# Two fused transformer layers on one Trainium2 core: an extra buffer for expert weights out of the descriptor ring, and another order of the first two expert blocks

**Trace summary.** How to read it: one execution, slowest core, us unless ns; L and a number is a source line. 1 busy time by engine, 2 the same in 40 slices (tenths; PEclk the granted TensorE clock), 3 DMA queues, 4 the chain that set the end, 5 groups by cost and what they waited for, 6 DMA issues and landing times.

```text
span 2057.6 us, 23256 instructions
## 1 busy us (share of the span) xinstructions
PE 1983.6 (96%) x9524; PEld 1409.8 (69%) x9524; DVE 1004.9 (49%) x1599; ACT 746.5 (36%) x1283; POOL 221.3 (11%) x271
## 2 busy tenths in 40 slices
PE   7999999999999999999999999999999998898888
PEld 6877788888888888887888776678886332233223
DVE  4376533445766642568888738664434211111113
ACT  5353332234444431456555533662333111111111
POOL 2000000002000000202111113110011221111110
PEclk9999999999999999999999999999999999999999
DMA  7231222243222242323333221112387999999998
GB/s 267 103 123 62 82 83 82 103 153 124 103 103 95 90 143 103 133 84 108 128 118 104 85 103 62 43 65 99 106 323 300 418 410 422 422 425 422 423 425 340
DMA packets 60602, 379.89 MB, mean 185 GB/s; under 512 B 13240, under 2 KB 13496, under 8 KB 28624
## 3 DMA queue, kind: packets, MB, share of 16 engines
q1 hardware_dynamic: 42336, 339.23, 42.7%
q0 software_dynamic: 17584, 38.09, 5.3%
q10 hardware_dynamic: 576, 1.09, 0.2%
HBM read 377.80 MB, written 27.89 MB: 197 GB/s over the span
## 4 chain that ended last, share of the span: by engine, by line
PE 77%; DMA 13%; DVE 6%; ACT 2%; POOL 1%; issue 1%; SPq 0%; DVEq 0%; ACTq 0%
PE PS L523 18%; PE PS L525 18%; PE PS L524 18%; DMA AR<-in_wexp 12%; PE PS L1290 7%; PE PS L984 3%; PE PS L1318 3%; DMA AR<-x2d 1%; PE PS L889 1%; DVE AR L1720 1%; PE PS L1036 1%; PE PS L1066 1%; POOL AR L2841 1%; DVE rf L1346 1%; PE PS L1054 1%
## 5 line engine op out<-in xcount | busy, mean ns | idle before, releaser
L523 PE MATMUL PS<-rf,rf 128*128 128x512 f32 (+1 forms) x1944 | 751.9, 387 | 5.4 <-DVE rf L1346 5.4
L525 PE MATMUL PS<-rf,rf 128*128 128x512 f32 (+1 forms) x1944 | 740.8, 381 | 0.0
L524 PE MATMUL PS<-rf,rf 128*128 128x512 f32 (+1 forms) x1944 | 740.5, 381 | 0.0
L1346 DVE TENSOR_TENSOR rf<-AR,rf 128x1024 fp32r<-128x1024 f32 (+1 forms) x228 | 286.0, 1260 | 334.4 <-ACT rf L2277 334.4
L523 PEld LDWEIGHTS PS<-rf,rf 128*128 128x128 f32 x1944 | 365.9, 188 | 81.7 <-DVE rf L1346 7.3
L525 PEld LDWEIGHTS PS<-rf,rf 128*128 128x128 f32 x1944 | 365.9, 188 | 70.9
L524 PEld LDWEIGHTS PS<-rf,rf 128*128 128x128 f32 x1944 | 366.2, 188 | 68.6 <-issue 1.2
L2277 ACT ACTIVATE rf<-AR 128x1024 fp32r<-128x1024 f32 (+1 forms) x228 | 245.3, 1084 | 257.4 <-PE PS L525 202.7
L1290 PE MATMUL PS<-AR 128*64 128x512 f32 x1024 | 264.9, 633 | 29.8 <-DMA AR<-in_wexp 29.8
L1290 PEld LDWEIGHTS PS<-AR 128*64 128x64 f32 x1024 | 81.3, 145 | 207.4 <-issue 159.4
L2219 DVE TENSOR_TENSOR AR<-AR,PS 128x256 f32<-128x256 f32 x31 | 13.1, 421 | 321.5 <-ACT AR L2830 321.5
(11 more groups left out here) (347 smaller groups left out, 1810.2 us busy)
## 6 DMA issues: line engine op xcount, KB each, us to landing
AR<-in_wpack SPq DMA_DIRECT2D x123, 1024.0 KB, 5.0
AR<-in_wexp SPq DMA_DIRECT2D x52, 2048.0 KB, 34.9
AR<-in_wexp SPq DMA_DIRECT2D x70, 1024.0 KB, 34.9
AR<-in_wexp SPq DMA_DIRECT2D x36, 512.0 KB, 8.8
AR<-acud POOLq DMA_DIRECT2D x16, 512.0 KB, 4.9
AR<-ya SPq DMA_DIRECT2D x4, 1024.0 KB, 7.8
bvec<-bv POOLq DMA_DIRECT2D x1, 2560.0 KB, 15.9
AR<-in_x SPq DMA_DIRECT2D x4, 512.0 KB, 7.7
```

Of the source, the lines that this page charges most:

```text
L523: e.i.matmul(o, ws[0], xs[0], start=start, stop=False)
L524: e.i.matmul(o, ws[0], xs[1], start=False, stop=False)
L525: return e.i.matmul(o, ws[1], xs[0], start=False, stop=stop)
L1346: e.i.tensor_tensor(rounded(p.place + p.width, p.width), src, rounded(p.place, p.width).bitcast(F32), ALU.subtract).then_inc(*tick("w_lo", ...
```

**Old kernel.**

| | us |
|---|---|
| three executions, median (lowest to highest) | 2058.34 (2056.51 to 2059.31) |
| the profiled execution | 2059.48 |
| its span, first to last instruction | 2057.6 |
| TensorE busy in the span (96%) | 1983.6 |
| VectorE busy (49%) | 1004.9 |
| ScalarE busy (36%) | 746.5 |
| GpSimd busy (11%) | 221.3 |
| mean granted TensorE clock | 0.988 of full |

**Computes.**

```python
h2 = rms_norm(x, norm2_g).reshape(b * s, d)          # 512 x 1024
g_sel = argmax(h2 @ w_rg + b_rg)                     # one of 8 groups
top_v, top_i = top_k(e_logits[g_sel], 2)             # 2 of the group's 8 experts
# each chosen expert e of 64, on the rows that chose it:
hid = jax.nn.silu(xb @ w_gate_e[e]) * (xb @ w_up_e[e])   # 1024 -> 256
y = hid @ w_down_e[e]                                    # 256 -> 1024
out = x + sum over a token's two experts of gate * y
```

**Patch.**

1. The program is built with a descriptor ring of 4096 bytes, and a new tensor EX of 3072 float32 columns takes 12288 bytes of each partition.
2. Expert 6's first 3072 gate/up columns are loaded into EX, right behind the last load for experts 0 to 5. The first 3072 columns of each later even expert up to 58 go where the even expert before it would have had them (`gate_cols`): expert 8's into the slot of expert 6, free after block 0's gate/up, and so on. The last 1024 columns stay in the expert's own slot. So each even expert's load is one of 3072 columns and one of 1024.
3. SyncE's order: in blocks 3 to 5 the first half of the odd expert alone waits for `gu_half`; behind `gu` follow the even expert's last 1024 columns, the odd expert's second half and the first 3072 columns of the next even expert. From block 7 on a block's own 3072 columns come behind its `gu` wait. Each block's down weights still follow its gate/up weights. For the last two blocks the odd expert's load goes first, and the even one's waits one block longer.
4. TensorE: block 1's gate/up products come ahead of block 0's turning of HS and down products, and block 2's rows are turned between these two. VectorE's and ScalarE's orders follow; from block 2 on the order is the old one. An even expert's products wait for the first load at k = 0 and for the rest at k = 6.

```diff
+        EX = ctx.enter_context(nc.sbuf_tensor("EX", [128, 3072], F32))
...
+        def gate_cols(n, lo, hi):
+
+            o = GUs[n % 6]
+            if n % 2 == 0 and 6 <= n < 60 and lo < 3072:
+                if n == 6:
+                    return EX[:, lo:hi]
+                o = GUs[(n - 2) % 6]
+            return area(o + lo, hi - lo)
...
-                        e.wait_ge(*at(f"gu{n % 6}", n))
+                        if j == 0 and 6 <= n < 60:
+                            e.wait_ge(*at(f"gx{blk % 4}", n))
+                            if k == 6:
+                                e.wait_ge(*at(f"gu{n % 6}", n))
+                        else:
+                            e.wait_ge(*at(f"gu{n % 6}", n))
...
+            gates(0)
+            first_scales()
+            weights()
+            turned_rows(1)
+            gates(1)
+            hidden(0)
+            turned_rows(2)
+            downs(0)
+            hidden(1)
+            downs(1)
+            for blk in range(2, NBLK):
+                if blk == END:
+                    overflow(e, tensor_more, before_end)
+                gates(blk)
+                if blk + 1 < NBLK:
+                    turned_rows(blk + 1)
+                hidden(blk)
+                downs(blk)
...
             downs_in(4)
-            for blk in range(NBLK):
+            e.wait_ge(*at("acc", ("so", 7)))
+            first_in(6)
+            for blk in range(3, END - 1):
                 n, m = 2 * blk, 2 * blk + 1
-                if blk < 3:
-                    continue
                 if blk < 6:
 
                     e.wait_ge(*at("acc", ("gu_half", blk - 3)))
-                    for x in (n, m):
-                        expert_in(f"gu{x % 6}", (x, "half"), x, area(GUs[x % 6], 2048), 0)
+                    expert_in(f"gu{m % 6}", (m, "half"), m, gate_cols(m, 0, 2048), 0)
                     e.wait_ge(*at("acc", ("gu", blk - 3)))
-                    for x in (n, m):
-                        expert_in(f"gu{x % 6}", x, x, area(GUs[x % 6] + 2048, 2048), 2048)
+                    rest_in(n, 3072)
+                    rest_in(m, 2048)
+                    first_in(n + 2)
                 else:
-                    gates_in(n)
-                    gates_in(m)
-                if blk == END:
-                    rest_in(n)
-                    rest_in(m)
+                    e.wait_ge(*at("acc", ("gu", blk - 3)))
+                    if blk > 6:
+                        first_in(n)
+                    rest_in(n, 3072)
+                    rest_in(m, 0)
                 downs_in(n)
                 downs_in(m)
+            n, m = 2 * END - 2, 2 * END - 1
+            e.wait_ge(*at("acc", ("gu", END - 4)))
+            rest_in(m, 0)
+            e.wait_ge(*at("acc", ("gu", END - 3)))
+            rest_in(n, 0)
+            downs_in(n)
+            downs_in(m)
+            n, m = 2 * END, 2 * END + 1
+            expert_in(f"gu{m % 6}", m, m, gate_cols(m, 0, 2048), 0)
+            e.wait_ge(*at("acc", ("gu", END - 2)))
+            expert_in(f"gu{n % 6}", n, n, gate_cols(n, 0, 2048), 0)
+            expert_in("gu_rest0", 0, n, gate_cols(n, 2048, 4096), 2048)
+            expert_in("gu_rest1", 0, m, gate_cols(m, 2048, 4096), 2048)
+            downs_in(n)
+            downs_in(m)
...
-    nc = _bacc.Bacc("TRN2", target_bir_lowering=False, num_devices=1)
+    nc = _bacc.Bacc("TRN2", target_bir_lowering=False, num_devices=1, dynamic_dma_scratch_size=4096)
```

More of the change, by code:

```diff
@@ L1285, in tensor @@
                         n = 2 * blk + j
-                        e.wait_ge(*at(f"gu{n % 6}", n))
+                        if j == 0 and 6 <= n < 60:
[4 more added lines that the diff above has]
+                            e.wait_ge(*at(f"gu{n % 6}", n))
                         if blk == END and k == 4:
                             e.wait_ge(*at(f"gu_rest{j}"))
-                        w = cut(area(GUs[n % 6], 4096), 8)
-                        m = e.i.matmul(PS[CAP * j:CAP * j + CAP, b, :], xt[:, k, CAP * j:CAP * j + CAP], w[:, k, :],
-                                       start=k == 0, stop=k == 7)
+                        m = e.i.matmul(PS[CAP * j:CAP * j + CAP, b, :], xt[:, k, CAP * j:CAP * j + CAP],
+                                       gate_cols(n, 512 * k, 512 * k + 512), start=k == 0, stop=k == 7)
                     if blk < 3 and k == 3:
@@ L1294, in tensor, with hidden @@
                 m.then_inc(*tick("acc", ("gu", blk)))
[L1295 to L1299, removed]
+            def hidden(blk):
+                s = blk % 2
                 b, was = banks.take(("ht", blk), ("v_out", ("hd", blk)))
@@ L2203, in over_slots, with hidden @@
                 e.i.tensor_copy(IA[:, 95:96], CA[:, 63:64]).then_inc(*tick("v_out", "be"))
[L2206 to L2211, removed]
+            def hidden(blk):
+                hs = HS[:, blk % 2, :]
+                e.wait_ge(*at("a_out", ("hs", blk)))
+                e.i.tensor_tensor(hs, hs, ps(("gu", blk))[:, 256:512], ALU.mult).then_inc(*tick("v_out", ("hm", blk)))
@@ new lines, in hidden_out, with rows_out @@
+            def hidden_out(blk):
+                e.wait_ge(*at("acc", ("ht", blk)))
+                e.i.tensor_copy(cut(HD[:, blk % 2, :], 2), cut(ps(("ht", blk))[:, 0:256], 2)).then_inc(
+                    *tick("v_out", ("hd", blk)))
+            def rows_out(blk):
+                e.wait_ge(*at("acc", ("dn2", blk, 0)))
+                if blk > 1:
+                    e.wait_ge(*at(f"scatter{blk % 2}", blk - 2))
+                e.i.tensor_copy(YE[:, blk % 2, 0:512], ps(("ye", blk, 0))).then_inc(*tick("v_out", ("ye", blk, 0)))
@@ new lines, in vector @@
+            e.wait_ge(*at("acc", "rs0"))
+            e.i.tensor_copy(col("rs0", 1), ps("rs0")[:, 0:1]).then_inc(*tick("v_out", "rs0"))
+            e.wait_ge(*at("a_out", ("hs", 0)))
+            e.i.scalar_tensor_tensor(out=HS[:, 0, :], in0=ps(("gu", 0))[:, 256:512], scalar=col("rs0", 1), in1=HS[:, 0, :],
+                                     op0=ALU.mult, op1=ALU.mult).then_inc(*tick("v_out", ("hm", 0)))
+            turned_rows(1)
+            e.wait_ge(*at("acc", "wts"))
+            e.i.tensor_copy(wts, ps("wts")[:, 0:1]).then_inc(*tick("v_out", "wts"))
@@ L2212, in vector @@
+            over()
+            hidden_out(0)
+            hidden(1)
+            turned_rows(2)
+            rows_out(0)
+            hidden_out(1)
+            over_slots()
+            rows_out(1)
+            for blk in range(2, NBLK):
                 if blk == END:
                     overflow(e, vector_more, before_end)
[L2214 to L2219, removed]
+                hidden(blk)
@@ L2230, in vector @@
[L2230 to L2233, removed]
+                hidden_out(blk)
+                rows_out(blk)
                 if blk == 9:
@@ L2811, in scalar, with hidden, rows_out @@
             e.i.activation(col("v2", 4), col("v2", 4), ACT.Exp).then_inc(*tick("a_out", "v2e"))
-            for blk in range(NBLK):
-                s = blk % 2
-                hs, ye = HS[:, s, :], YE[:, s, :]
+            def hidden(blk):
+                e.wait_ge(*at("acc", ("gu", blk)))
+                if blk > 1:
+                    e.wait_ge(*at("acc", ("ht", blk - 2)))
+                e.i.activation(HS[:, blk % 2, :], ps(("gu", blk))[:, 0:256], ACT.Silu).then_inc(*tick("a_out", ("hs", blk)))
+            def rows_out(blk):
+                e.wait_ge(*at("acc", ("dn2", blk, 1)))
+                if blk > 1:
+                    e.wait_ge(*at(f"scatter{blk % 2}", blk - 2))
+                e.i.activation(YE[:, blk % 2, 512:1024], ps(("ye", blk, 1)), ACT.Copy).then_inc(*tick("a_out", ("ye", blk, 1)))
+            e.wait_ge(*at("acc", ("gu", 0)))
+            e.wait_ge(*at("v_out", "rs0"))
+            e.i.activation(HS[:, 0, :], ps(("gu", 0))[:, 0:256], ACT.Silu, scale=col("rs0", 1)).then_inc(*tick("a_out", ("hs", 0)))
+            turned_rows(1)
+            hidden(1)
+            turned_rows(2)
+            rows_out(0)
+            rows_out(1)
+            for blk in range(2, NBLK):
                 if blk == END - 3:
@@ L3083, in gates_in, with first_in, rest_in @@
             def gates_in(n):
[L3086 to L3093, removed]
+                e.wait_ge(*at(*GU_FREE[n]))
+                expert_in(f"gu{n % 6}", n, n, area(GUs[n], 4096), 0)
+            def first_in(n):
+                expert_in(f"gx{n // 2 % 4}", n, n, gate_cols(n, 0, 3072), 0)
+            def rest_in(n, lo):
+                expert_in(f"gu{n % 6}", n, n, gate_cols(n, lo, 4096), lo)
             def downs_in(n):
```

21 lines of the change are left out of this document (6 added, 15 removed).

**After the run.** The kernel needs nearly the same time, 0.29% more.

The changed kernel takes 2064.12 us in the median of 7 runs (2062.3 to 2066.3); the kernel before, with runs taken beside it added, 2058.07 in the median of 7 (2055.16 to 2059.31). The ratio is 1.0029, 95% interval 1.0019 to 1.0039: slower by 6.0 us, 3.9 to 8.0. The forecast was 2064.6, slower; the range 2059.2 to 2067.7.

What follows compares the result with a forecast made beforehand. The experts' weight queue was taken to bound the kernel; 4.0 us for the later wait plus 2.3 us for packets made 6.3 us, so 2065.8 for the profiled execution and 2064.6 against the 2058.34 median, range 2059.2 to 2067.7.

Steps and rivals of the forecast that it cites:

- The frame: Whole kernel: the end moves only with weights moved when queue q1 last becomes continuously busy, and the later cost per byte.
- The wait: Block 0's down products end at 1595.2 against 1587.34, delaying SyncE's loads behind that wait: loss 4.0 us.
- rival 2: Clock back at about 1582 in block 1's gate/up: loss 2.3 us, 2062.9 with packets paid; chance 0.16, 0.10 with packets free.
- The packets: Split loads in 24 blocks, experts 12 to 58: eight packets more per transfer engine each, 12 ns apiece, 2.3 us.
- rival 1: Split loads: added packets overlap with others' data and cost nothing, leaving 4.0 us, 2062.3; chance 0.17, 0.10 with clock sooner.
- rival 4: Split loads: every added load pays a start as after an empty queue, up to 38 us, some 2096; chance 0.04.
- The ring: GpSimd's transfers with a quarter of the descriptor space: cost nothing; one stalled issue would be 1 us.
- The tail: At the end, experts 61 and 60 change places and wait one block longer for their slots: costs nothing.
- the two terms: Loss of 4.0 us from the later wait on block 0's down products, and 2.3 us for added packets.
- Rival 3: Early 1.5 MiB wins: queue 3.9 us ahead at 1587.3, 2.3 paid back, 2056.7; chance 0.11, shared with unseen gains.

Runs made afterwards that it cites:

- experiment 2: Kernel before with only the engines' new order, without EX, ring and SyncE's loads as before: 2065.48 us, ratio 1.0035.
- experiment 3: Changed kernel with the down weights of experts 6 and 7 issued behind block 4's gate/up loads in SyncE's list: 2057.7 us, ratio 0.9996.
- experiment 4: Kernel before with only the even experts' gate/up loads of blocks 6 to 29 split into 3072 and 1024 columns: 2059.48 us, ratio 1.0007.
- experiment 5: Kernel before with every weight load from expert 12 on in pieces of 1024 columns (4 KB rows): 2073.25 us, ratio 1.0075.
- experiment 6: Kernel before with a descriptor ring of 4096 bytes and nothing else: 2057.77 us, ratio 0.9999.
- experiment 1: Changed kernel with the engines' old order (block 0's down products ahead of block 1's gate/up): 2057.69 us, ratio 0.9997.
- experiment 7: Kernel of experiment 3 with even experts' loads unsplit from expert 24 on and the last two blocks loading as before: 2055.62 us, ratio 0.9985 to kernel before.
- experiment 8: Kernel of experiment 7 with expert 7's and 8's first loads cut in quarters, the first issued earlier: 2056.17 us, ratio 0.9993 to kernel before.
- experiment 9: Kernel of experiment 7 with expert 8's early 3072 columns loaded in three pieces of 1024: 2055.39 us, single run.
- experiment 10: Kernel of experiment 7 with the loads behind a block's gate/up reordered, the even expert's last 1024 columns last: 2057.21 us, single run.

**Why the prediction was right.**

**The frame** (the end follows the weight queue) held: the sums of the table lie within 1 us of the medians, with late and early queues, with and without split loads, and within one execution the start of block 30's products follows the counts to 1 us.

**The wait.** That SyncE's order stays and block 0's down products come later is what happened: experiment 2 loses 7.4 us by the order alone, experiment 3 removes the loss by moving that wait and nothing else. Its size was off. The prediction let the clock come back at 1585.45 and had gate/up 1 end at 1590.1 and the issue at 1595.2; the clock was back by 1582.5, gate/up 1 ended at 1588.77, the issue came at 1593.63. That is rival 2 (1588.4, 1593.5). The queue's deficit by 1600 against the same profile is 2.7 us; rival 2 had 2.3, the forecast 4.0. The queue was empty for 6 us (1588.5 to 1594.5) and not for 10. What the prediction held against rival 2 was the clock in one execution; experiments 4 to 6, with the same products in the same order up to there, have it back at full 1.2 to 1.6 us earlier, some 0.5 of it because all lies earlier there.

**The packets.** 2.3 us forecast; 2.0 by the counts of the changed kernel, 1.5 by those of experiment 4. The forecast took 8 packets more on each engine for a split load, where the counts have 9 (144 for 16 engines), and charged the end the whole 12 ns of engine time of a packet, which experiment 5 confirms, where the end pays 8.6; the two deviations partly cancel. Rivals 1 and 4 fall. The half-MiB loads did not cost the 5.7 us or more that had been estimated for them from the Trainium skill, page "DMA: Bandwidth & Descriptors", section "Bandwidth", where 1 MB alone moves at 341 GB/s (in a transfer issued from GpSimd); the 300 loads of 512 KB in experiment 5 cost 15.5 us together, 0.05 us each, against 0.24 by that estimate (5.7 / 24).

**The ring** at nothing: experiment 6 agrees. **The tail** at nothing: block 30's products start on the landing as before, and the two terms leave nothing over.

**Why the number fits better than its steps.** From profile to profile the change cost 4.6 us (2059.48 to 2064.12), not 6.3: rival 2's 2.3 + 2.3. From median to median it cost 6.0. The prediction took 1.3 us too much for the wait, by the clock, and 0.3 too much for the packets. On the other side, it worked from the times of a profile that lay 1.4 us above the median of its kernel, and expected the changed kernel's profile to lie above its median in the same way; that one lay exactly on it. The two errors cancel. The 2064.6 against 2064.12 is thus partly luck; the sign, the mechanism and the two terms are not. Rival 2 with its 2062.9 was the better account of the trace.

**Rival 3**, the gain by the early 1.5 MiB, is what experiments 1, 3 and 7 give once the wait is not later. Of the 3.9 us that it named, 1.8 to 3.0 arrive by 1600; part may be lost on the slow bundle, which was not shown. The split takes 1.4 and 1.6 us of it again in experiments 1 and 3, and 0.4 in experiment 7.

**What to carry to other kernels.**

Where the end is bound by one queue of transfers, count what it has moved at the last moment when it ran dry: a step brought forward on an engine can be late for the one release that the queue's issuer waits for, and everything behind that wait waits too. Before moving engine work ahead, look at which wait comes next in the issuer's list, and move that wait as well; here this single edit was worth 6.4 us. Extra rows have a price in a full queue, so split loads only for as long as the split is needed.

**What the runs showed of the hardware that was not expected.**

The granted clock falls from full to half (1.2 GHz) behind block 0's gate/up, while TensorE goes through forty products of one column each (the scales and the weights, 1576.74 to 1579.06 in the changed kernel) and shows no idle time. It is back at full by 1582.5 in the changed kernel, where gate/up of block 1 follows the turning at once; at 1585.5 in the profile of before, where TensorE had a pause of 0.58 us ahead of the down products; and near 1586 in experiment 8, after the pause of 1.36 us. But the order of the products does not settle it: experiments 4 to 6, with the order of before, had it back between 1583.8 and 1584.3, and in experiment 9 it did not fall at all, though TensorE was idle there for 0.90 us:

```profile
1576.00:1588.00 12.00, 11.10 (x87) 6.32 (x86) 4.50 (x24) 3.29 (x7) 0.99 (x1) 1.00 0.99 357
```

What decides it is open; a forecast should carry more than one moment. The like happens at the end. Gate/up of block 30 took 7.09 us in the profile of before and 8.79 in that of experiment 2 below, where TensorE had waited for the weights and the clock was at half for part of it (0.69 granted from 2022 to 2026). The last block's gate/up then starts 14.31 us after block 30's instead of 12.62. Such a block 30 (8.79 or 8.81 us) stands in the profiles of experiments 1, 2, 4, 7 and 10; those of 1, 2, 4 and 7 lie 2.0 to 2.7 us above the medians of their kernels, those of the other kernels with several runs from 0.8 below to 1.5 above. So these 1.7 us may be much of the scatter between executions of one kernel; only profiled executions can show it.

```profile
2023.38 8.79 PE PS L1291 x30
...
2037.69 6.89 PE PS L1291 x32
```

```profile
2022.00:2026.00 4.00, 2.62 (x8) 0.82 (x10) 0.00 (x0) 0.00 (x0) 0.66 (x1) 0.69 1.01 408
```
